# Bias rows written contiguously, sample state two convolution blocks later, and two places of w_out's loads in a hybrid decoder step

## The edit

- The bias rows are made from `crow` itself (partitions 32 to 54, 1024 columns) as two rows of `bhl`, which now lies in memory that the convolution's `cbuf` uses later; two DMAs write w0's and a0's high and low part as whole rows. ScalarE waits for them (BIAS) before its first taps copy.
- The state's transposes stand behind pw1 of blocks 2 and 3, the products behind blocks 4 to 7.
- w_out 0 to 2 for the next group wait, as 3 to 7 do, for the transposes of x.
- In the second MLPs w_out 6 and 7 stand ahead of w_in 5 and 6.

```diff
-    bhl = sb("bhl", [128, 2, 2, 8], BF16)
-    b32c = ar.take([128, 2, 8], F32)
     blkf = ar.take([128, 128], F32)
+    bhl = ar.take([128, 2, 1024], BF16)
...
@@ TensorE, taps @@
-                if g == 0 and j == 0:
-                    w.wait_ge(*ACTS.at(3, "e%d" % t))
+                if g == 0 and j in (1, 2):
+                    w.wait_ge(*ACTS.at(2 * j - 1, "e%d" % t))
@@ TensorE, sconv_rows @@
+                if i % 2 == 0:
+                    w.wait_ge(*ACTD.at(i // 2, "c%d" % h))
@@ TensorE and ScalarE, conv @@
-                if g == 0 and j < 2:
-                    sconv_rows(2 * j)
-                    sconv_rows(2 * j + 1)
+                if g == 0 and 2 <= j < 4:
+                    sconv_rows(2 * j - 4)
+                    sconv_rows(2 * j - 3)
@@ ScalarE, taps @@
+                if cj == 0:
+                    w.wait_ge(BIAS, 32)
@@ VectorE, conv @@
-                if g == 0 and j >= 2:
-                    for k in ((0, 1), (2,), (3,), (4,), (5,), (6, 7))[j - 2]:
-                        sconv_mul(k)
+                if g == 0 and j >= 4:
+                    sconv_mul(2 * j - 8)
+                    sconv_mul(2 * j - 7)
@@ VectorE, set-up @@
-        for x, row in enumerate((R_W0, R_A0)):
-            ins = dve.tensor_copy(out=b32c[:, x, :], in_=cT[:, :, row:row + 1].rearrange("p k o -> p (k o)"))
-        ins.then_inc(*DVE0.step(0, "b32c"))
-        w.wait_ge(*DVE0.at(0, "b32c"))
-        dve.tensor_copy(out=bhl[:, :, 0, :], in_=b32c).then_inc(*DVE0.step(0, "bhi"))
+        dve.tensor_copy(out=bhl[32:NVEC, 0, :], in_=crow[32:NVEC, :]).then_inc(*DVE0.step(0, "bhi"))
         w.wait_ge(*DVE0.at(0, "bhi"))
-        dve.tensor_tensor(out=bhl[:, :, 1, :], in0=b32c, in1=bhl[:, :, 0, :], op=ALU.subtract).then_inc(*DVE0.step(0, "blo"))
+        dve.tensor_tensor(out=bhl[32:NVEC, 1, :], in0=crow[32:NVEC, :], in1=bhl[32:NVEC, 0, :], op=ALU.subtract).then_inc(*DVE0.step(0, "blo"))
@@ POOL, conv_weights @@
                     for x in ((), (0, 1, 2), (3, 4, 5), (6, 7))[q]:
-                        if x == 3:
-                            w.wait_ge(*PEL.at(g * NROW + NROW - 1, "t1"))
+                        w.wait_ge(*PEL.at(g * NROW + NROW - 1, "t1"))
@@ POOL, mlp_weights @@
                 win_load(g, l, 2)
-                wout_load(g, l, 6)
-                wout_load(g, l, 7)
             for q in range(3, 8):
                 if g == 0 and l == 0 and 4 <= q < 7:
                     wout_load(g, l, q - 4)
+                if l == 1 and q in (5, 6):
+                    wout_load(g, l, q + 1)
                 w.wait_ge(*PEM.at(r * 64 + 8 * (q - 3) + 7, "n"))
                 win_load(g, l, q)
@@ SP @@
-            w.wait_ge(BIAS, 64)
+            w.wait_ge(BIAS, 32)
...
-                for x in range(2):
-                    for y in range(2):
-                        sp.dma_start(out=bias_rows[x, y].rearrange("(k p) -> p k", p=128), in_=bhl[:, x, y, :],
-                                     allow_slow_non_contiguous=True).then_inc(BIAS, 16)
+                for y in range(2):
+                    sp.dma_start(out=bias_rows[:, y, :], in_=bhl[R_W0:R_W0 + 2, y, :]).then_inc(BIAS, 16)
```

More of the change, by code:

```diff
@@ L265, in build @@
     POOL0 = seq("pool_setup", ["if0", "ident"] + ["s%d" % i for i in range(7)] + ["masks"])
-    DVE0 = seq("dve_setup", ["xz", "onesv", "blk0", "blk", "identb", "cT", "kk2", "Ekk", "EB", "b32c", "bhi", "blo", "Brk", "Bkk0", "Bkk1", "c0", "c1", "init"])
+    DVE0 = seq("dve_setup", ["xz", "onesv", "blk0", "blk", "identb", "cT", "kk2", "Ekk", "EB", "bhi", "blo", "Brk", "Bkk0", "Bkk1", "c0", "c1", "init"])
     PE0 = seq("pe_setup", ["crow", "b0", "b1"])
```

## What the kernel has to compute

```
u = h @ w_pw1 + b_pw1;  u = u[:, :D] * sigmoid(u[:, D:])          # D = 1024
full = concat([buf, u]);  c = depthwise_conv(full, w_dw[31, D]) + b_dw
out = silu(layernorm(c)) @ w_pw2 + b_pw2;   new state = full[:, -30:]
w_log = -softplus(-(w0 + tanh(xw @ w1) @ w2)) - 0.5               # RWKV: w0, a0 are the bias rows
a = sigmoid(a0 + (xa @ a1) @ a2)
h = h + square(relu(rmsnorm(h) @ w_in)) @ w_out                    # after each mixer, 1024 -> 4096 -> 1024
```

## Where the time went without the edit

| | us |
|---|---|
| median of 3 runs | 2893.08 (2875.52 to 2907.95) |
| profiled execution | 2871.18 |
| its span on core 5, the slowest | 2869.4 |
| spans of the eight cores | 2812.9 to 2869.4 |
| TensorE matmuls, busy | 2368.1 (83%) |
| VectorE, busy | 1517.3 (53%) |
| ScalarE, busy | 1059.5 (37%) |

### Profiler output for the unedited kernel

How to read it: one execution, slowest core, us unless ns; L and a number is a source line. 1 busy time by engine, 2 the same in 40 slices (tenths; PEclk the granted TensorE clock), 3 DMA queues, 4 the chain that set the end, 5 groups by cost and what they waited for, 6 DMA issues and landing times.

```text
span 2869.4 us, 80811 instructions; the slowest of 8 cores (2812.9 to 2869.4 us)
## 1 busy us (share of the span) xinstructions
PE 2368.1 (83%) x34292; PEld 1698.7 (59%) x34292; DVE 1517.3 (53%) x2794; ACT 1059.5 (37%) x1879; POOL 130.6 (5%) x170
## 2 busy tenths in 40 slices
PE   3697995889689779799588868987979949886897
PEld 2464554878556546466487855655646638775465
DVE  3246317788445643665778844225363167884332
ACT  1124214676422121430467733212153136773321
POOL 0100010000000000000000000000000100000000
PEclk7898997899699989899799969998989969996899
DMA  9845618000685455360800067435433190006621
GB/s 69 126 68 69 94 9 126 4 4 5 99 127 76 101 117 80 45 98 31 133 4 5 4 102 106 60 87 99 73 59 62 9 125 4 5 4 107 102 33 41
DMA packets 147641, 184.41 MB, mean 64 GB/s; under 512 B 19446, under 2 KB 100598, under 8 KB 147255
## 3 DMA queue, kind: packets, MB, share of 16 engines
q0 software_dynamic: 129216, 147.86, 36.7%
q1 hardware_dynamic: 18071, 31.39, 4.5%
HBM read 313.45 MB, written 15.73 MB: 115 GB/s over the span
## 4 chain that ended last, share of the span: by engine, by line
PE 72%; DMA 8%; DVE 7%; issue 6%; ACT 4%; SPq 1%; POOL 0%; another core or an unknown queue 0%; DVEq 0%; ACTq 0%; POOLq 0%
PE ps L528 16%; PE ps L517 14%; PE ps L548 10%; PE ps L449 8%; PE ps L597 7%; PE ps L435 4%; DMA ring<-w_in 3%; PE ps L672 2%; PE ps L876 2%; DMA y_p<-A 2%; DMA A<-sconv 2%; DVE A L1361 2%; PE ps L501 1%; PE ps L810 1%; SPq L2116 1%
## 5 line engine op out<-in xcount | busy, mean ns | idle before, releaser
L528 PE MATMUL ps<-A 128*128 128x352 bf16 (+1 forms) x3072 | 461.0, 313 | 0.0
L517 PE MATMUL ps<-A,ring 128*128 128x352 bf16 (+1 forms) x2304 | 370.4, 325 | 37.3 <-DMA ring<-w_in 19.5
L528 PEld LDWEIGHTS ps<-A 128*128 128x128 bf16 x3072 | 300.6, 98 | 159.3
L548 PE MATMUL ps<-A 64*64 64x64 bf16 x12144 | 318.4, 201 | 73.8 <-issue 55.0
L548 PEld LDWEIGHTS ps<-A 64*64 64x64 bf16 x12144 | 283.3, 117 | 121.2 <-issue 114.6
L1459 DVE TENSOR_TENSOR A<-ps,A 128x352 bf16<-128x352 f32 (+1 forms) x384 | 201.9, 526 | 266.3 <-ACT A L1036 263.7
L517 PEld LDWEIGHTS ps<-A,ring 128*128 128x128 bf16 x2304 | 231.4, 101 | 175.3 <-issue 44.9
L1036 ACT ACTIVATE A<-ps 128x352 f32<-128x352 f32 (+1 forms) x384 | 178.7, 465 | 345.4 <-DVE A L1459 252.9
L1046 ACT ACTIVATE A<-ps 128x512 bf16<-128x512 f32 (+1 forms) x429 | 241.0, 592 | 137.6 <-PE ps L548 129.8
L597 PE MATMUL ps<-A 128*128 128x64 bf16 x6336 | 235.6, 203 | 24.7 <-issue 15.3
L946 ACT ACTIVATE A<-hT 128x1408 bf16<-128x1408 f32 (+1 forms) x60 | 79.1, 1370 | 449.4 <-DVE hT L1465 373.4
(11 more groups left out here) (220 smaller groups left out, 2807.8 us busy)
## 6 DMA issues: line engine op xcount, KB each, us to landing
A<-w_out POOLq DMA_DIRECT2D x48, 1024.0 KB, 24.4
ring<-w_in POOLq DMA_DIRECT2D x36, 1024.0 KB, 11.4
ring<-w_pw POOLq DMA_DIRECT2D x24, 512.0 KB, 9.8
A<-w_in POOLq DMA_DIRECT2D x12, 1024.0 KB, 12.8
A<-xp SPq DMA_DIRECT2D x15, 512.0 KB, 11.1
y_p<-A SPq DMA_DIRECT2D x15, 512.0 KB, 3.9
ring<-w_pw POOLq DMA_DIRECT2D x6, 1024.0 KB, 9.4
A<-w_r POOLq DMA_DIRECT2D x3, 2048.0 KB, 22.0
```

Source lines behind the costliest of these rows:

```text
L517: ins = pe.matmul(ps[n % 8][:, 0:width(g, l, t)], lhsT=W[:, k, (f % 4) * 128:(f % 4) * 128 + 128], rhs=mhn[:, k, tw(g, l, t)], start=(k == ...
L528: ins = pe.matmul(ps[n % 8][:, 0:width(g, l, t)], lhsT=wo[:, f, o * 128:(o + 1) * 128], rhs=hid[:, f, tw(g, l, t)], start=(f == 0), stop=( ...
L548: ins = pe.matmul(ps[b][q, j * 64:(j + 1) * 64], lhsT=L[q, j, :], rhs=Rr[q, j, :], start=(pi == 0), stop=(pi == len(pairs) - 1))
```

## A guess before measuring

It took strided bias writes to bound the start, w_out traffic the seams, and late w_in the second MLPs. 53 + 27 + 15 = 95 us off 2871.2 gave 2776, scaled to 2797; 8-in-10 range 2766 to 2832.

## On the chip

Run time went down by 3.4%.

| | us |
|---|---|
| before, median of 4 runs | 2887.36 (2875.52 to 2907.95) |
| after, median of 4 runs | 2781.32 (2770.49 to 2792.64) |
| ratio | 0.966, 95% interval 0.961 to 0.971 |
| profiled execution of after | 2792.64 |
| its span on core 3, the slowest | 2790.9 |

The medians lie 106 us (3.7%) apart; by the ratio the change saves 3.4% (2.9 to 3.9), some 98 us. The forecast was 2797, 96 us under the median that stood beside it.

A forecast was written before the change was run, and what follows sets the result against it.

The forecast's parts named there:

- Bias rows: Start of group 0: contiguous rows bring the first taps at 44.6 instead of 104.58 us, 60.0 us gained.
- By SP's queue and by the DMA engines.: Start: strided writes hold SP's queue for 36.89 us and accompany pw1's weight packets about one for one.
- The state two blocks on: Conv of group 0: state transposes paid later, 6.9 us, leaving 53 us; the state's loads expected to be hidden.
- The first rival: Start: pw1's weights are late by themselves, so the start gives 21 instead of 53 us; 2829 us, chance 0.10.
- Seams: Between token groups: w_out 0 to 2 behind x's transposes speeds the stores, 27 us gained, range 20 to 31.
- 17 and 10: Gains in us at the first and second seam, from stores leaving faster without w_out beside them.
- The second rival: First seam: stores wait for x in SP's queue, not w_out; 7 of 27 us left, 2817 us, chance 0.08.
- Second MLPs: w_in matmuls of three groups: waits for w_in 3 go, some remains at w_in 6; 15 us gained, range 3 to 24.
- The third rival: Second MLPs: the wait only moves from w_in 3 to w_in 6; 3 of 15 us gained, 2809 us, chance 0.12.
- The slower case: Start: ScalarE's wait for the bias rows replaces the removed waits; whole gain gone at 154 us, chance 0.02.
- The sum: Whole kernel: 53 + 27 + 15 = 95 us off the profiled 2871.2, so 2776, scaled to the median 2797.

The follow-up runs named there:

- strided_back2: Changed kernel with all four bias-row writes strided again, ahead of the state loads: ratio 0.984 (0.977 to 0.991) to the kernel before.
- strided_second: Changed kernel with the four strided bias writes issued behind the second state load: ratio 0.983 (0.979 to 0.988) to the kernel before.
- strided_half: Changed kernel with two strided bias writes ahead of the state loads, two behind: no ratio; x's transposes to first pw1 matmul 59.7 us instead of 17.2.
- rows_only: Kernel before with only the contiguous bias rows and ScalarE's wait for them: ratio 0.982 (0.978 to 0.986), 51 us.
- state_back: Changed kernel with the state's transposes back behind pw1 of blocks 0 and 1, rows contiguous: ratio 0.966 (0.963 to 0.969) to the kernel before.
- w02_back: Changed kernel with w_out 0 to 2 again ahead of x's transposes: ratio 0.973 (0.969 to 0.977), changed kernel 0.964 on the same chip.
- strided_late: Changed kernel with four strided bias writes behind the state loads and three small ones: no ratio; first taps to layer norm 152.5 us instead of 110.1.
- the last version: Changed kernel with group 0's w_out 0 to 2 ahead of w_in 0, second MLPs' w_out 6 and 7 behind w_in 6 and 7: 0.959, 2781.81 us.
- after_again: The changed kernel unaltered, run again beside other kernels on the same chip: ratio 0.964 (0.961 to 0.967) to the kernel before, median 2797.47 us.

## Review

### Why the prediction was right, point by point

- *Bias rows.* The forecast of 53 us for the start, net of the state's transposes, came out as 54.6 by the mean. The steps hold one by one on core 5. Set-up is 1.1 us longer (13.12 to 14.20), pw1 starts at 31.50 (32.1), the taps at 45.2 (44.6), and the transposes are paid later with 6.0 us (6.9), as 110.1 against 104.1 from the first taps to the layer norm.
- *"By SP's queue and by the DMA engines."* Both are real, but they are not of one size. Of the 55 us the state's lateness behind SP's queue is 13 (strided_back2 against before); the rest is the engines' share, which strided_second and strided_half show with SP out of the way. That the packets take turns one for one is so, but the cost of the elements lies mostly in the few packets that take microseconds. The prediction did not have these; it took the delay as a whole from rows 1 and 3.
- *The state two blocks on* was costed as hidden, and nothing was claimed for it alone. rows_only and state_back show that it is worth nothing once the rows are contiguous.
- *The first rival*, weights late by themselves, falls: pw1 was not released by them, and their packets moved at 136 GB/s. The prediction took the equal counts of rows 3 as evidence against the arbitration that the Trainium skill describes (DMA: Bandwidth & Descriptors, "Queues, rings and completion order"), a whole packet of typically 9 to 17 descriptors from one ring before the next. That does not follow, since turns of any equal length give equal counts, and would hold the weights too. The order of the records decides: in this mix a turn was one element and one packet of weights (98% of the elements in strided_half), not 9 or more.
- *Seams.* 27 us forecast, 24.7 by the mean and 29.3 on core 5; 28 when w_out alone is put back. The terms were 17 and 10; the means are 15.0 and 9.7. Within the first, two errors cancel on core 5, which is luck: the stores began 7.7 us behind x's issue instead of some 10, and five took 10.73 us instead of 7.7. The second rival, stores waiting for x, falls by w02_back, where x's place is the same.
- *Second MLPs.* 15 us forecast, within 3 to 24. The mean is 11.9, core 5, on which the forecast was worked out, 19.9, and undoing it alone costs 7.6. The new wait is where it was expected, at w_in 6, with 3.27 us in group 0, but groups 1 and 2 have none on that core (1.1 us and slow matmuls were expected in each). The mean gain is smaller because core 5 had the longest waits before: 265 us in three stages there, 254 on the mean. So the term was taken from the slowest core and was too large for the others, and twice what undoing the move shows. The third rival, 3 us, was too low.
- *The slower case*, ScalarE waiting for the rows, falls: its first taps copy is released by TensorE.
- *The sum.* 95 us were forecast. The stages give 91 by the mean and 104 on core 5; the medians lie 106 apart, 98 by the ratio. One execution of each kernel is traced, and between these two the slowest core gains 78.5 us only: core 3 of the changed kernel has 16 us more in w_out (last section) and 11 us more in the RWKV stages than core 5 had before (1178 against 1166). Such spread was not in the forecast, and the experiments don't tell what sets it. So the parts bear the forecast out; that the median came this near to it is in part luck.

What the study had wrong was my expectation of strided_late. It did reckon with w_out and the convolution's last weights meeting the elements one for one, but counted 38 us for it, which is 2048 packets at the 54 a us of rows 3 (2415 in 45 us). In the run it went at 41 a us (3307 in 80 us), and 1234 of these were w_out's, in the same queue as the weights. The later part of strided_half's loss was missed in the same way.

### What to carry to other kernels

A DMA of a few KB can be the dearest transfer in a kernel if it goes element by element. Here its price wasn't its bytes: the packets of the other queue took turns with its elements, and some of them took microseconds. So lay small tensors out in whole rows, or else put such writes where no load is awaited. When two parts of a change cure the same wait, undo each alone: here one of them carried everything. Prefetches for a later stage are cheapest behind the loads that the present stage waits for (or well ahead of them, as group 0's w_out in the last version), and this is read from what stands ahead of the late load in its queue.

### What the hardware showed unexpectedly

*The time of a packet beside elements.* In strided_half the 433 weight packets took 81.9% of 16 engines' 10 us, 303 ns each. In the changed kernel 3519 of them took 111.7% of 13 us, 66 ns each (more than one is under way in an engine). These are means: in both kernels half of the 512 B packets take 59 or 60 ns, and in strided_half a few long ones make the difference. The elements' own packets took 24 ns each by the same count (429, 6.4%). So the profile books the slowness on the weights, and whoever looks for the culprit by the queue's share of time finds the victim.

*A clock between the two levels.* In the profiled execution of the changed kernel TensorE of cores 2 and 3 ran group 0's first w_out at a granted clock of 0.81, between its two levels of 1.2 and 2.4 GHz (0.50 and 1.00 in this column). Busy time by engine (us, count), then PEclk, DMA share and GB/s, 300 to 315 us on core 3 and on core 5:

```profile
300.00:315.00 15.00, 15.00 (x85) 9.02 (x83) 1.57 (x3) 0.00 (x0) 0.00 (x0) 0.81 0.00 1
```

```profile
300.00:315.00 15.00, 15.00 (x103) 9.87 (x101) 1.58 (x3) 0.00 (x0) 0.00 (x0) 1.00 0.00 1
```

Both engines were busy without a gap, and did 85 and 103 matmuls. On cores 2 and 3 the stage took 92.2 us from its first matmul to its last, instead of 76.2 on the other six. These 16 us are part of what makes core 3 the slowest core of that execution. What caused it stays open: in after_again the stage takes 76.2 us.
